# Products without a use on TensorE at sublayer boundaries and in attention groups without side work

## What was changed

`keep_busy(n)` emits n products of a bf16 identity with the bf16 causal mask (512 columns) into the bank that is next in turn, once that bank is drained. Their result isn't read. They come in `fill` in attention for each step that the queue could not give (six for each), in `pre_norm` after the transposes (six), and in `finish` ahead of the normalization (twelve). Memory attention gets the plan (1, 1). The copies that make the two bf16 masks become two blocks on VectorE, and `pre_norm` emits its six only after the code that makes the causal mask has been emitted.

```diff
+        def keep_busy(n):
+
+            bank = banks[turn["bank"] % 8]
+            if bank.held:
+                return
+
+            @block.tensor
+            def _(pe):
+                pe.wait_ge(*bank.drained)
+                for _ in range(n):
+                    pe.matmul(bank.t[:, :], bf_ident[:, :], bf_causal[:, :], start=True, stop=True)
+
         def fill(n=1):
 
             while n > 0 and fillers:
@@
                     fillers.pop(0)
                 else:
                     n -= 1
+            if turn["gentle"] and n > 0:
+                keep_busy(6 * n)
@@ def pre_norm
             groups = half(0).groups + half(HALF).groups
+            if masks_there:
+                keep_busy(6)
             rstd_rows(src, r, start, x_ready[1])
@@ def finish
                 r = stat[:, 60:62]
+                keep_busy(12)
@@
+        masks_there = []
+
         def masks():
 
             @block.vector
             def _(dve):
                 dve.wait_ge(*more_landed.now())
                 dve.tensor_copy(bf_causal[:, :], causal).then_inc(*dve_did.up())
+            masks_there.append(dve_did.now())
+
+            @block.vector
+            def _(dve):
                 dve.tensor_copy(bf_short[:, 0:TT * NC], C("cmp")).then_inc(*dve_did.up())
@@ def memory_attention
-            attention(groups)
+            attention(groups, None, lambda i: (1, 1))
```

## The program it belongs to

```python
def first_block(x, mem, ...):
    for layer in range(DEPTH):
        g = sandwich_g[layer]
        h = rms_norm(x, g[0])
        y = even_mixer(h, ...) if layer % 2 == 0 else diff_mixer(h, ...)
        x = x + rms_norm(y, g[1])
        y = memory_cross_attention(rms_norm(x, g[2]), rms_norm(mem, mem_norm_g[layer]), ...)
        x = x + rms_norm(y, g[3])
        x = x + rms_norm(swiglu(rms_norm(x, g[4]), ...), g[5])
    return x

def second_block(x, ...):
    for l in range(DEPTH):
        x = x + 0.5 * swiglu_2(rms_norm_2(x, ffn1_norm[l]), ...)
        z = rms_norm_2(x, mix_norm[l]) @ w_in[l]
        (na_q, na_k, na_v, gq, gk, gv, gr, gfl, gbl, c_q, c_kv, k_rope, gates) = split_cols(z, IN_SPLITS)
        ...
        y_na = neighborhood_attention(qa, ka, va, na_rpb[l])
        ...
        mixed = gt[:, :, 0] * (y_na @ w_br_na[l]) + gt[:, :, 1] * (y_gla @ w_br_gla[l]) + gt[:, :, 2] * (y_mla @ w_br_mla[l])
        x = x + mixed @ w_out[l]
        x = x + 0.5 * swiglu_2(rms_norm_2(x, ffn2_norm[l]), ...)
    return x
```

## Where the time went without the edit

| | |
|---|---|
| time, median of 3 runs | 2435.87 us (2432.83 to 2440.7) |
| the profiled execution | 2435.56 us, span 2433.9 us |
| TensorE busy | 2164.7 us (89%) |
| VectorE busy | 1266.0 us (52%) |
| ScalarE busy | 1024.7 us (42%) |
| mean granted TensorE clock | 0.927 |
| chain that ended last | TensorE 76%, VectorE 8%, issue 8%, ScalarE 4%, GpSimd 3% |

### One profiled run, no edit

One profiled execution on the slowest core, in us unless ns is written; L12 is line 12 of the kernel. 1 busy time (PEld: TensorE's weight loads), 2 busy tenths in 40 slices (PEclk: granted clock), 3 DMA queues, 4 the chain that ended last, 5 costly groups with the idle time before them and its releaser, 6 DMA issues.

```text
span 2433.9 us, 26665 instructions
## 1 busy us (share of the span) xinstructions
PE 2164.7 (89%) x9943; PEld 1751.3 (72%) x9956; DVE 1266.0 (52%) x1767; ACT 1024.7 (42%) x1507; POOL 160.3 (7%) x200
## 2 busy tenths in 40 slices
PE   6968779989778999999879789999999978879998
PEld 5746658877567887887757657887887757757887
DVE  4335555555655555555546545555555545555554
ACT  4234444443444444344335344444444436334442
POOL 0010000000100000000301210000000302120000
PEclk8877879999889999999889979999999888979999
DMA  8212235554124554554523324655555534224553
GB/s 263 76 54 87 79 108 185 185 167 152 44 87 150 189 189 157 189 190 162 151 87 118 126 70 156 190 188 169 184 188 171 167 100 130 86 75 146 187 187 103
DMA packets 247751, 346.14 MB, mean 142 GB/s; under 512 B 28292, under 2 KB 177608, under 8 KB 247624
## 3 DMA queue, kind: packets, MB, share of 16 engines
q1 hardware_dynamic: 245816, 340.37, 43.6%
q10 hardware_dynamic: 1264, 2.79, 0.3%
q0 software_dynamic: 544, 1.29, 0.2%
HBM read 343.35 MB, written 2.33 MB: 142 GB/s over the span
## 4 chain that ended last, share of the span: by engine, by line
PE 76%; DVE 8%; issue 8%; ACT 4%; POOL 3%; ACTq 0%; DVEq 0%; POOLq 0%
PE bank L594 23%; PE bank L595 22%; PE bank L596 22%; DVE w_lo L455 3%; PE bank L812 1%; PE bank L959 1%; PE bank L1089 1%; PE bank L533 1%; ACT w_hi L450 1%; ACT h_hi L569 1%; DVE jobstat L843 1%; ACT probs L868 1%; DVE x L1250 1%; PE bank L953 1%; DVE h_lo L585 1%
## 5 line engine op out<-in xcount | busy, mean ns | idle before, releaser
L455 DVE TENSOR_TENSOR w_lo<-raw,w_hi 128x2048 fp32r<-128x2048 f32 (+5 forms) x453 | 735.5, 1644 | 501.0 <-ACT w_hi L450 500.2
L594 PE MATMUL bank<-w_hi,h_hi 128*128 128x512 f32 (+4 forms) x1936 | 786.1, 406 | 110.6 <-DVE w_lo L455 54.6
L595 PE MATMUL bank<-w_lo,h_hi 128*128 128x512 f32 (+4 forms) x1936 | 768.3, 397 | 0.0
L596 PE MATMUL bank<-w_hi,h_lo 128*128 128x512 f32 (+4 forms) x1936 | 766.9, 396 | 0.0
L450 ACT CAST w_hi<-raw 128x2048 fp32r<-128x2048 f32 (+5 forms) x453 | 613.6, 1380 | 292.9 <-PE bank L596 282.1
L594 PEld LDWEIGHTS bank<-w_hi,h_hi 128*128 128x128 f32 x1936 | 383.8, 198 | 201.7 <-issue 47.1
L596 PEld LDWEIGHTS bank<-w_hi,h_lo 128*128 128x128 f32 x1936 | 383.1, 198 | 75.3
L595 PEld LDWEIGHTS bank<-w_lo,h_hi 128*128 128x128 f32 x1936 | 384.7, 199 | 68.5
L594 PE MATMUL bank<-w_hi,ff_hi 128*128 128x512 f32 x528 | 206.0, 390 | 0.0
L596 PE MATMUL bank<-w_hi,ff_lo 128*128 128x512 f32 x528 | 205.5, 389 | 0.0
L595 PE MATMUL bank<-w_lo,ff_hi 128*128 128x512 f32 x528 | 205.5, 389 | 0.0
(11 more groups left out here) (248 smaller groups left out, 1673.6 us busy)
## 6 DMA issues: line engine op xcount, KB each, us to landing
raw<-in_ffn_w SPq DMA_DIRECT2D x176, 512.0 KB, 4.5
raw<-in_w_in SPq DMA_DIRECT2D x52, 1024.0 KB, 5.1
raw<-in_ffn_w SPq DMA_DIRECT2D x44, 1024.0 KB, 4.9
raw<-in_ffn_wg SPq DMA_DIRECT2D x44, 512.0 KB, 4.0
raw<-in_ffn_wu SPq DMA_DIRECT2D x44, 512.0 KB, 5.0
raw<-in_ffn_wd SPq DMA_DIRECT2D x22, 1024.0 KB, 4.9
raw<-in_od_w_in SPq DMA_DIRECT2D x12, 1024.0 KB, 5.2
raw<-in_w_out SPq DMA_DIRECT2D x8, 1024.0 KB, 5.0
```

The source lines that it names most:

```text
L455: dve.tensor_tensor(lo_[:, cs], raw_[:, cs], hi[:, cs].bitcast(F32), ALU.subtract).then_inc(*dve_did.up())
L594: pe.matmul(out, x_hi, u.hi[:, k, cols_], start=start, stop=False)
L595: pe.matmul(out, x_hi, u.lo[:, k, cols_], start=False, stop=False)
L596: return pe.matmul(out, x_lo, u.hi[:, k, cols_], start=False, stop=stop)
```

## Timing with the edit

Slower: a run takes 1.1% more time than it did.

The changed kernel takes 2460.73 us (2459.33 to 2462.94, 4 runs) against 2437.33 us for the kernel before in the same comparison. The ratio is 1.0107, with a 95% interval from 1.0085 to 1.0128: slower by 23.4 us by the medians. The forecast was 2448 us.

The account below looks back on a forecast made before the run. TensorE, the busiest engine, was taken to set the span in most stages. From 2436 us, + 24 - 12 - 8 + 4 + 2 gave 2446, taken as 2448 us, range 2433 to 2464; chance of slower 0.67.

Parts of the forecast that it names:

- the neighborhood attention, forecast at +24 us: Neighborhood attention: 132 added products per layer overrun the gaps and delay the next gemm, +12 us a layer, +24 in all.
- 17 us had been worked out: Neighborhood attention, TensorE's order walked: real groups end at about 1288.6, where before the next gemm began at 1271.16.
- where 5 had been assumed: After neighborhood attention: about 2 us off for the gemm's cold start and some 3 recovered in the next stage.
- The price of one product: Added mask products: estimated 0.22 us each at full clock, or 29 us for the 132 per layer.
- the boundaries, a gain of 12 us: Sublayer boundaries: twelve products fit the 5 us wait for x and may lift the following gemms' half clock, -12 us.
- another +2 for the six products ahead of each gemm: Before each gemm where the clock is already full: the six products cost about +2 us.
- the row behind it: Clock row [rows 3], read as the gemms behind boundaries at half clock: 0.52 over the 5 us after one boundary.
- Memory attention, forecast at -8 us: Memory attention and its following gemm at about half clock: 36 products fill waits, about 4 us back in each of two.
- The groups of the even mixer without side work, forecast at +4 us: NSA groups without side work: limited by VectorE, the products partly delay their scores, +4 us.
- raised to +12: Whole kernel: sum 2446 us taken as 2448, because the added products are surer than the clock gains.
- The forecast of the other side: Next stage absorbs most neighborhood delay, only +4 a layer remains, boundary cold stretches go: about 2424 us; chance of faster 0.14.

## Looking back

### Why the prediction was right in its direction and too small in its size

**Main cause: the neighborhood attention, forecast at +24 us, measured at +26.7 us.** Each of its missing side steps is replaced by six products, 132 per layer, most of them in blocks of 30. TensorE takes its instructions in order, so what such a block needs beyond the wait it stands in delays the scores, transposes and gemms behind it. The blocks last 6.5 us, the waits that could hold three of the four 3.85, 1.10 and 4.03 us, and one block stood where there was no wait at all. With these products alone the kernel took 2463.5 us against 2436.8 us; with everything but them it took 2435.1 us, the time of the kernel before. With three products per missing step in place of six, at the same places, it took 2439.4 us, a loss of 2.6 us. So the loss is the products' own time beyond the waits. The count of 132, the order of the blocks and the delay of the gemm behind them came as forecast: 14 us later in the profile, from a start 2.4 us earlier, which is 16.3 us where 17 us had been worked out. Of that, 3.2 us a layer came back, where 5 had been assumed, so 13.1 and 12.9 us remained in the two layers.

The price of one product was put at 0.22 us, from two mask products that took 0.53 us to the start of the next; half of that is 0.27 us, so the row alone doesn't give the 0.22. It was right all the same: 30 in a row took from 1263.86 to 1270.35, 0.216 us each. "TensorE: Matmul & The Clock Gate" of the Trainium skill, in the section "Wait — 56ns, not 53.3ns?", has 215.7 ns from start to start for 512 columns at the full clock, and the trace agrees.

**The step that failed: the boundaries, a gain of 12 us forecast from the low clock of the gemms behind them, with another +2 for the six products ahead of each gemm.** With only the boundary products the kernel took 2440.7 us against 2436.8 us, ratio 1.0015 (0.9997 to 1.0032), and with only the twelve after each sublayer 2438.1 us, ratio 1.0009 (0.9994 to 1.0024). Neither shows a gain. In place of -10 us the two together measured +3.9 us: the term is off by 14 us by the medians.

Four things were wrong in it. First, the row behind it was misread. Its five microseconds at 0.52 (745 to 750 us) lie mostly over the transposes of x, which wait for VectorE; the gemm starts at 749.07 and is at the full clock within 1 us. Over the first 6 us of the six gemms the granted clock before was 0.72, 0.64, 1.00, 0.54, 0.94 and 0.99, about 14 us at the low level. At the full clock that is worth 7 us at the most (an estimate, half of the 14), and not 12. Second, the way through a boundary is not TensorE's: from the last product the normalization runs over ScalarE, VectorE and GpSimd, x arrives about 5 us later, and the first transposes are released by it; faster transposes then wait for the second half of x. With the twelve alone the way from the last product to the next gemm took within 0.04 us of what it took before, at all six boundaries. Third, twelve products directly behind the gemm fill the first 2.8 us of this wait only. The clock falls in the rest of it anyway, later, and in the boundary after the second memory attention the low stretch moved from the wait and the transposes onto the first 4 us of the gemm. Fourth, with the six ahead of the gemm its clock was higher (about 4 us at the low level instead of 14), but they stand on the way: with them it was longer by 2.0 us over the six boundaries. In the changed kernel x came 1.18 us earlier than before at one of them and the gemm only 0.15 us earlier. In the second block they cost almost nothing. So the +2 was about right, and the -12 was not there. Why the boundary products together show no gain at all by the medians, where these figures would leave about 3 us, stays open.

**Memory attention, forecast at -8 us.** The mechanism was right. Between its short groups TensorE waits for the softmax, the kernel before ran through most of the first memory attention at a granted clock of 0.50 to 0.57, and the gemm behind it began at 0.51. With 36 products in each of the two attentions and nothing else, the clock stayed at 1.00 and the kernel took 2428.7 us against 2436.8 us, ratio 0.9968 (0.9954 to 0.9982), which is 8.1 us, from 4.4 to 11 us. That the sum came out at 8 is in part luck: the forecast was 4 us in each, from a row of the first alone, while the profiles show 3.2 and 1.3 us at the places themselves, and the second ran at 0.56 to 0.98 before. What makes the rest of the 8.1 us is not shown.

**The groups of the even mixer without side work, forecast at +4 us.** No run isolates them. In the profile of the changed kernel the stretch with these products came out 3.1 us longer than before.

**The sum.** The forecast had +24 - 12 - 8 + 4 + 2 = +10 us and was raised to +12; 23.4 us were measured. The parts measured by themselves are +26.7, +3.9 for twelve and six together, -8.1 and +3.1, in sum +25.6 us. The largest term was right to within 3 us. The boundary terms, off by 14 us, are what the sum lacked. The forecast of the other side, that the next stage takes up the neighborhood's delay, did not come true: 3.2 of 16.3 us came back there. TensorE was busy for 95% of the 57 us behind the attention already before the change, so there was little room.

### What to carry to other kernels

A product without a use is free only as far as it fits the wait that it stands in, so count the products in each place and hold their time against that wait; the rule of six for each missing step gave 6.5 us to a wait of 1.1 us. In this kernel they paid in the memory attention, where short waits follow one another, real products lie between them at the low clock, and a gemm follows directly. They didn't pay where another engine sets the way, and a burst at the start of a long wait moved the fall of the clock onto the work behind it. Before a low clock in a window is counted as time to be won, look at which instructions lie in the window and what released them.

### What was not expected of the hardware

A good part of the low clock can be taken away with little time to show for it. By the mean granted clock the changed kernel has 236 us at 1.2 GHz and the kernel before 355 us. With everything but the neighborhood's products the mean was 0.944, or 2 x 0.056 x 2430.3 = 272 us at the low level, 83 us less than before, and the time was the same (ratio 0.9994, 0.998 to 1.0007). Some of what the clock gave back was spent on the added products again, about 3 us in the even mixer and 2 us at the boundaries. But half of 83 us would be 41 us, and the low clock over waits of TensorE, or over groups that other engines released, had nothing to give; how the 83 us divide was not measured. "TensorE: Matmul & The Clock Gate" of the Trainium skill says in the section "What's actually happening" that the clock is either at half or at full rate and never between; the windows that lie wholly in one state here show 0.50 and 1.00, and the trace agrees.

The placing of low stretches also differs before the first added product is reached: the kernel with the boundaries alone had the same TensorE instructions as the kernel before up to 288 us and was 8 us late there in its profile, with 24 us more at the low clock. Of a single profile a difference of that size proves nothing, and the kernel before alone ranged over 19 us in 25 runs (2426.94 to 2446.28 us).
